# Latent attention: a pair's value products in one visit, one matmul for a block of keys and all later queries

## The edit

Three things change together. `turned_x` becomes one tensor of 20 blocks of 128 columns, laid out so that for each head and key block `j` the turned weights of query blocks `j` to 3 lie side by side (for the odd head the blocks of a unit are turned in reverse order). The values of a pair are one visit, with one matmul for each key block and head over all later queries (512, 384, 256 and 128 columns); the visit stands ahead of the next pair's first turn. The last pair has two visits, query blocks 0 to 2 ahead of its seventh turn and block 3 at the end. The ring of weights `probs_x` becomes four tensors of fitting widths, to make room.

```diff
-        probs_x = at("probs_x", 186, [P, 4, S])
-        turned_x = [[at(f"turned_x{s}{ti}", kb, [P, (ti + 1) * P]) for ti, kb in enumerate(kbs)]
-                    for s, kbs in enumerate(((49.5, 201, 198, 194), (55.5, 48.5, 199.5, 196)))]
+        probs_x = [at(f"probs_x{i}", kb, [P, w]) for i, (kb, w) in
+                   enumerate(((48.5, 3 * P), (190, 3 * P), (186, S), (188, S)))]
+        turned_x = at("turned_x", 192, [P, 20, P])
+
+        def turned_block(s, j, ti):
+
+            return 16 - 4 * j + ti if s else 3 * j + ti
...
                 for j in range(ti + 1):
-                    mm = pe.transpose(bank[6][:, j * P:(j + 1) * P], probs_x[:, n % 4, j * P:(j + 1) * P], ident[:, :])
+                    k = ti - j if h % 2 else j
+                    mm = pe.transpose(bank[6][:, k * P:(k + 1) * P], probs_x[n % 4][:, j * P:(j + 1) * P], ident[:, :])
                 mm.then_inc(x_turn, 1)
 
-            def pair_values(p, half):
-
-                pe.wait_ge(x_turned_out, 8 * p + 4 * half + 4)
-                if p and not half:
+            def pair_values(p, first, end):
+
+                pe.wait_ge(x_turned_out, 8 * p + 2 * end)
+                if p and not first:
                     pe.wait_ge(x_out, p)
-                for ti in (2 * half, 2 * half + 1):
-                    for j in range(ti + 1):
-                        for s in range(2):
-                            h = 2 * p + s
-                            mm = pe.matmul(bank[7][64 * s:64 * s + 64, ti * P:(ti + 1) * P],
-                                           v_tok[:, j, h * VD:(h + 1) * VD], turned_x[s][ti][:, j * P:(j + 1) * P],
-                                           start=(j == 0), stop=(j == ti))
+                for j in range(end):
+                    q = max(j, first)
+                    for s in range(2):
+                        h, b = 2 * p + s, turned_block(s, j, q)
+                        mm = pe.matmul(bank[7][64 * s:64 * s + 64, q * P:end * P], v_tok[:, j, h * VD:(h + 1) * VD],
+                                       turned_x[:, b:b + end - q, :].rearrange("p a b -> p (a b)"), start=(j == 0),
+                                       stop=(j == end - 1))
                 mm.then_inc(x_sum, 1)
...
+                if p and i == 0:
+                    pair_values(p - 1, 0, NT)
+                if not more and i == 6:
+                    pair_values(p, 0, NT - 1)
                 head_turn(n)
                 if last:
                     column_tile(st["mix_gate"][2 * p + 1], of_u2, part=(i, i + 1))
-                if n and n % 4 == 0:
-                    pair_values((n - 4) // 8, (n - 4) // 4 % 2)
-            pair_values(XH // 2 - 1, 1)
+            pair_values(XH // 2 - 1, NT - 1, NT)
...
                 if n >= 8:
-                    act.wait_ge(x_sum, n // 4 - 1)
-                act.copy(turned_x[h % 2][ti][:, :], bank[6][:, 0:(ti + 1) * P]).then_inc(x_turned_out, 1)
+                    act.wait_ge(x_sum, n // 8)
+                first, step = (turned_block(1, ti, ti), 4) if h % 2 else (ti, 3)
+                act.copy(turned_x[:, first:first + step * ti + 1:step, :],
+                         bank[6][:, 0:(ti + 1) * P].rearrange("p (a b) -> p a b", b=P)).then_inc(x_turned_out, 1)
```

More of the change, by code:

```diff
@@ L2038, in head_probs @@
                 act.wait_ge(x_max, n + 1)
-                act.activation(probs_x[:, n % 4, 0:W], probs_x[:, n % 4, 0:W], ACT.Exp, bias=x_cols[:, 1, n:n + 1],
+                act.activation(probs_x[n % 4][:, 0:W], probs_x[n % 4][:, 0:W], ACT.Exp, bias=x_cols[:, 1, n:n + 1],
                                scale=-1.0, accum_out=x_cols[:, 2, n:n + 1]).then_inc(x_probs, 1)
@@ L2095, in _ @@
                 act.activation(o_hi[i][:, :], o_raw[:, i, :], ACT.Copy).then_inc(hi_ready, 1)
-            act.wait_ge(x_sum, XH)
+            act.wait_ge(x_sum, XH // 2 + 1)
             act.activation(o_hi[KD - 1][:, :], bank[7][:, :], ACT.Copy).then_inc(hi_ready, 1)
@@ L2839, in head_max @@
                 dve.wait_ge(x_logits, n + 1)
-                dve.tensor_tensor_reduce(out=probs_x[:, n % 4, 0:W], in0=bank[3 + n % 3][:, 0:W],
+                dve.tensor_tensor_reduce(out=probs_x[n % 4][:, 0:W], in0=bank[3 + n % 3][:, 0:W],
                                          in1=mask_x[:, S - W:S], scale=r_qk[:, h // 2 % 2, q:q + 1], scalar=3e38,
@@ L2848, in head_scaled @@
                 link(dve.reciprocal(x_cols[:, 3, n:n + 1], x_cols[:, 2, n:n + 1]))
-                dve.tensor_scalar(probs_x[:, n % 4, 0:W], probs_x[:, n % 4, 0:W], x_cols[:, 3, n:n + 1], 0.5,
+                dve.tensor_scalar(probs_x[n % 4][:, 0:W], probs_x[n % 4][:, 0:W], x_cols[:, 3, n:n + 1], 0.5,
                                   ALU.mult, ALU.mult).then_inc(x_scaled, 1)
@@ L2901, in _ @@
                 if p and i == 1:
-                    dve.wait_ge(x_sum, 2 * p)
+                    dve.wait_ge(x_sum, p)
                     dve.tensor_copy(o_raw[:, p - 1, :], bank[7][:, :]).then_inc(x_out, 1)
@@ L2921, in _ @@
                 low(o_raw[:, i, :], o_hi[i][:, :], o_lo[i][:, :])
-            dve.wait_ge(x_sum, XH)
+            dve.wait_ge(x_sum, XH // 2 + 1)
             low(bank[7][:, :], o_hi[KD - 1][:, :], o_lo[KD - 1][:, :])
```

## The computation

```python
def blocked_causal_attention(q, k, v):
    scale = dk ** -0.5
    ...
        s = jnp.einsum('bqhd,bkhd->bhqk', qb, k).astype(jnp.float32) * scale
        qpos = start + jnp.arange(ATTN_Q_BLOCK)
        s = jnp.where(qpos[:, None] >= key_pos[None, :], s, -jnp.inf)
        p = jax.nn.softmax(s, axis=-1).astype(v.dtype)
        return jnp.einsum('bhqk,bkhd->bqhd', p, v)
```

## The kernel as it stood

| | |
|---|---|
| median of 3 runs | 1617.56 us (1617.46 to 1617.88) |
| the profiled execution's own time | 1617.49 us |
| its span in the profile | 1615.7 us |
| PE busy | 1595.4 us (99%) |
| DVE busy | 1039.4 us (64%) |
| ACT busy | 742.2 us (46%) |
| POOL busy | 660.4 us (41%) |
| PE's share of the chain that ended last | 84% |
| value matmuls of the latent attention (L1354) | 320 records, first start at 970.1 us, last at 1162.6 us |
| copies of turned weights (L2047) | 64, 27.1 us busy |

### Its profile

One profiled execution on the slowest core, in us unless ns is written; L12 is line 12 of the kernel. 1 busy time (PEld: TensorE's weight loads), 2 busy tenths in 40 slices (PEclk: granted clock), 3 DMA queues, 4 the chain that ended last, 5 costly groups with the idle time before them and its releaser, 6 DMA issues.

```text
span 1615.7 us, 22383 instructions
## 1 busy us (share of the span) xinstructions
PE 1595.4 (99%) x7908; PEld 1269.6 (79%) x7927; DVE 1039.4 (64%) x1662; ACT 742.2 (46%) x1287; POOL 660.4 (41%) x307
## 2 busy tenths in 40 slices
PE   7999999999999999999999999999999999999999
PEld 6688777777888888777778877778788888888887
DVE  6699586677337877777785068887676765566100
ACT  5423465565345554555553245454534443434220
POOL 4344563333454244344464432222254344444442
PEclk9999999999999999999999999999999999999999
DMA  6243222214333144211113322121333233333331
GB/s 212 79 118 97 87 79 66 66 53 143 92 105 100 57 132 146 79 53 51 44 63 104 92 65 67 53 66 53 112 93 104 78 105 91 102 93 101 95 97 60
DMA packets 40370, 143.40 MB, mean 89 GB/s; under 512 B 4500, under 2 KB 5172, under 8 KB 39900
## 3 DMA queue, kind: packets, MB, share of 16 engines
q1 hardware_dynamic: 37600, 131.96, 26.9%
q10 hardware_dynamic: 2684, 10.27, 1.8%
HBM read 137.63 MB, written 4.58 MB: 88 GB/s over the span
## 4 chain that ended last, share of the span: by engine, by line
PE 84%; issue 9%; DVE 3%; POOL 2%; ACT 2%; DMA 0%; POOLq 0%; DVEq 0%; ACTq 0%
PE bank L792 18%; PE bank L794 18%; PE bank L793 18%; PE bank L1447 4%; PE bank L1448 4%; PE bank L1449 4%; POOL w_lo L652 2%; PE bank L1333 2%; PE bank L844 1%; PE bank L843 1%; PE bank L845 1%; PE bank L1354 1%; PE bank L1342 1%; PE bank L1236 1%; PE bank L1242 1%
## 5 line engine op out<-in xcount | busy, mean ns | idle before, releaser
L652 POOL TENSOR_TENSOR w_lo<-w_raw,w_hi 128x1024 fp32r<-128x1024 f32 x241 | 592.5, 2462 | 919.4 <-ACT w_hi L1477 782.0
L792 PE MATMUL bank<-u_hi,w_hi 128*128 128x512 f32 x768 | 324.0, 422 | 1.6 <-ACT gm L2032 0.8
L1477 ACT ACTIVATE w_hi<-w_raw 128x1024 fp32r<-128x1024 f32 x197 | 207.3, 1056 | 210.3 <-PE bank L794 169.1
L794 PE MATMUL bank<-u_hi,w_lo 128*128 128x512 f32 x768 | 300.6, 391 | 0.0
L793 PE MATMUL bank<-u_lo,w_hi 128*128 128x512 f32 x768 | 299.6, 390 | 0.0
L792 PEld LDWEIGHTS bank<-u_hi,w_hi 128*128 128x128 f32 x768 | 144.4, 188 | 42.3 <-issue 10.2
L794 PEld LDWEIGHTS bank<-u_hi,w_lo 128*128 128x128 f32 x768 | 144.1, 188 | 31.6
L793 PEld LDWEIGHTS bank<-u_lo,w_hi 128*128 128x128 f32 x768 | 144.7, 188 | 30.2 <-issue 2.4
L1447 PE MATMUL bank<-u_hi,w_hi 128*128 128x512 f32 x288 | 112.0, 389 | 0.0
L1448 PE MATMUL bank<-u_lo,w_hi 128*128 128x512 f32 x288 | 112.0, 389 | 0.0
L1449 PE MATMUL bank<-u_hi,w_lo 128*128 128x512 f32 x288 | 112.0, 389 | 0.0
(11 more groups left out here) (480 smaller groups left out, 3411.9 us busy)
## 6 DMA issues: line engine op xcount, KB each, us to landing
w_raw<-weights SPq DMA_DIRECT2D x243, 512.0 KB, 3.6
xt<-x_t SPq DMA_DIRECT2D x8, 256.0 KB, 6.5
hank<-bias_dram ACTq DMA_DIRECT2D x8, 256.0 KB, 4.0
xt<-x_t ACTq DMA_DIRECT2D x1, 2048.0 KB, 9.1
h_dram<-h_res ACTq DMA_DIRECT2D x1, 2048.0 KB, 7.7
h_res<-h_dram ACTq DMA_DIRECT2D x1, 2048.0 KB, 7.5
out<-h_res SPq DMA_DIRECT2D x8, 256.0 KB
p_val<-p_t ACTq DMA_DIRECT2D x1, 512.0 KB, 11.2
```

Of the source, the lines that this page charges most:

```text
L652: pool.tensor_tensor(w_lo[:, j, :], w_raw[:, j, :], w_hi[:, j, :].bitcast(F32), ALU.subtract).then_inc(w_lo_ready, 1)
L792: pe.matmul(o, hi, xh, start=(i == 0), stop=False)
L794: mm = pe.matmul(o, lo, xh, start=False, stop=(i == n - 1))
L1477: act.activation(w_hi[:, c % RING, :], w_raw[:, c % RING, :], ACT.Copy).then_inc(w_hi_ready, 1)
```

## On the chip

Change in run time: +0.24%.

The changed kernel takes 1621.62 us (median of 12 runs, 1621.09 to 1621.72) against 1617.7 us before (12 runs, 1617.46 to 1617.94). The ratio is 1.0024, 95% interval 1.0016 to 1.0031: about 3.9 us slower. The span of the profiled execution went from 1615.7 to 1619.3 us.

A forecast was written before the change was run, and what follows sets the result against it. PE was taken as the bound in the latent attention. Dropping one visit in seven pairs saves 2.2 us (1615.3 us), or nothing if first records run alone (1617.5 us); forecast between them 1616.3 us, range 1613.8 to 1618.0.

The forecast's parts named there:

- PE works without a break: In the latent attention, PE was taken as the bound, with dense products filling softmax waits and only single waits left, such as 0.8 us.
- ACT, DVE and memory have slack: In the latent attention these were said not to bound, so any PE time saved should reach the end.
- Both wait for the same copy, so no wait is added for seven pairs: Values now precede the turn they used to follow; both need the same copy, so zero added waits in seven pairs.
- Entering and leaving a visit costs 0.32 us: On PE, each value visit costs 0.32 us besides streaming; one visit fewer in seven pairs saves 2.2 us with perfect overlap.
- The first long record of a visit runs alone: A visit's first value record overlaps nothing: 0.43 us with 512 columns, cancelling the saving, 1617.5 us; held slightly likelier than perfect overlap.
- The strongest way to a slower kernel: Long half-width value records don't overlap at all: 2.1 us more a pair, some 17 us, 1634 us; slower overall given 0.06.
- the rivals: Alternatives for value records: perfect overlap 1615.3 us, first record alone 1617.5 us (about equally likely), or no overlap 1634 us.
- two records run side by side: Half-width value records, alternating between two halves, come every 0.054 us on PE, so two seem to overlap.

## Review

### Why the prediction was wrong

The kernel was forecast at 1616.3 us (range 1613.8 to 1618.0) and took 1621.62 us; slower by over 0.2% had been given a chance of 0.06.

The main cause: the change took PE work out of a stretch of each pair of heads in which PE was the bound by only 0.12 us. A turn is PE's transposing of the softmax weights of one unit, a pair has eight, and a visit is a run of value products. From a pair's fifth turn to its seventh, a chain runs beside PE that took 4.76 to 4.78 us in every run that kept its steps and in which it set the seventh turn: ACT's copy of the turned weights, ACT's high part of the next dense weights, POOL's low part of them, and DVE's scaling of the seventh unit, which in each of these runs ended 0.28 or 0.29 us after POOL's operation. The old first visit, 1.0 us long, stood in that stretch and filled it to 4.89 us. Without it PE has 3.9 us of work there and waits 0.9 us. The visit that replaced both stands at the start of the next pair, where PE had no idle time to hide it, and costs 0.54 us more than the one it replaced there. That is 0.5 us more in a pair (27.9 to 28.4 us).

Runs show it from several sides (beside them the kernel before took 1617.4 to 1617.5 us). With the two visits back in their old places and the new matmuls kept, the kernel took 1616.98 us. With the new place and the old matmuls, it took 1621.62 us, the same as the changed kernel. With one visit kept and one block of dense work (three matmuls, 0.69 us) taken from behind the seventh turn and put in between the fifth and the seventh turn, 1616.79 us. With such a block put ahead of the fifth turn instead, 1621.38 us, since the chain starts at that turn and moves with it. With ACT's high part put ahead of its copy, so that POOL was done when DVE began to scale, 1618.49 us: the wait for the scaled weights went, and the one for the next pair's key features stayed, which DVE's own steps cause; a pair took 28.0 us.

Point by point:

- "PE works without a break", "ACT, DVE and memory have slack", so PE time saved reaches the end: this step failed. 0.4 us of PE work was saved in a pair, and 0.94 us of new waits came in its place. It was read from busy shares and from the list of waits, where only single waits stood. A list of waits tells that nothing ended later than PE, not by how much. In this stretch DVE's scaling ended at 1030.14 us and the turn that needs it started at 1030.32 us; 1.0 us of PE work was about to be removed there.
- "Both wait for the same copy, so no wait is added for seven pairs": wrong for the same reason. The visit itself waits for nothing in seven pairs; I looked for new waits only where it was put, not where it was taken away. Both new waits, 0.54 us for the next pair's key features and 0.40 us for scaled weights, stand where the old visit was.
- Entering and leaving a visit costs 0.32 us: the mechanism was right, the size a little low. One visit in place of two saved 1.84 + 1.00 - 2.42 = 0.4 us of PE work in a pair. With the waits filled by a moved block, a pair took 27.74 us against 27.9 us before.
- The first long record of a visit runs alone and gives the saving back, 0.43 us: false. In the same place, a visit of 16 records of 128 to 512 columns took 2.37 us and one of 40 records of 128 columns 2.40 us; 8 long ones took 0.87 us where 12 short ones took 0.88 us. The length of the records is worth next to nothing either way.
- The strongest way to a slower kernel was named as long half-width records that don't overlap, 1634 us. They cost per column what the short ones do; the kernel became slower in another way, and that way was not among the rivals. That two records run side by side is inferred from their distance: no run has half-width matmuls in one half alone.

The sum: five middle pairs at 0.5 us are 2.5 us; the first pair is even (26.53 us against 26.6 us); the stretch from the next-to-last pair's start to the output projection grew from 45.78 to 47.16 us, that pair's 0.5 us and 0.9 us in the last pair. Together 3.8 us, against 3.9 us in the medians. The trace of the changed kernel shows where the last pair's 0.9 us lie: the whole visit of the pair before stands in it in place of that visit's second half (2.42 us against 1.84 us), and PE idles some 0.4 us ahead of the last pair's own first visit, until ACT has copied its sixth turn. No run tested these two apart; the 0.9 us were gone with the visits in their old places and there with one visit.

The Trainium skill, page "SBUF — State Buffer", section "Who interferes with whom", has the rule for the held operation: DVE's one-tensor operations in a fast mode, and its operations with two SBUF inputs beside a POOL operation that reads SBUF, share ports with POOL, and whichever begins first keeps the other out for its whole length. The traces agree: DVE's scaling took 0.49 us with POOL idle and 1.83 us begun 0.83 us after POOL, and a two-input operation was held too (1.92 us, where another such operation of that size took 0.69 us). So the changed kernel with the seventh unit scaled by a two-input operation took 1623.54 us: 0.27 us a pair came on top of the chain.

The Trainium skill, page "TensorEngine Tiling (Array Packing)", section "When to Use Tiling", gives twofold column tiling for a left operand with 64 free columns, here the values. The traces agree: a record of 128 columns came every 0.054 us, against 0.11 us for a turn at full width, and longer records cost as much per column.

### What to carry to other kernels

Where one engine is busy nearly all the time, some stretches still belong to a chain of other engines that ends just ahead of it; before moving work out of a stretch, measure how long the chain beside it takes there and how much earlier than needed it ends. Moving work is only worth something between the two points that the chain connects: 0.7 us of dense work, taken from behind the chain's end, gained nothing when put ahead of its start (1621.38 us against 1621.62 us) and 4.8 us in the whole kernel when put inside (1616.79 us). And look among the busy rows for one operation that lasts several times as long as its twins (1.83 against 0.48 us): here that was a hold by POOL that no list of waits shows.

### What the runs showed of the hardware

DVE's scaling of 128x512 fp32 took 0.49 us with POOL idle and 1.83 us or 2.53 us when it began 0.83 or 0.14 us after the start of a POOL operation of 2.38 or 2.39 us; in both cases it ended 0.28 us after POOL. A DVE operation with two inputs in SBUF, begun 1.02 us after POOL, ended 0.55 us after it and took 1.92 us. DVE's multiplications with one input in PSUM (key features) took 0.68 us beside POOL as without it. The chain ahead of one turn on PE thus went over four engines, though none of the data that the seventh turn needs passes through POOL.

Half-width fp32 matmuls that alternate between the two halves of the bank cost the same in all in records of 128 columns and of 128 to 512 (2.40 us in 40 records, 2.37 us in 16). At 0.054 us for 128 columns, a visit of them amid full-width matmuls cost some 0.3 us besides the streaming (1.84, 1.00 and 2.42 us in all, of which 1.52, 0.65 and 2.16 us are streaming).
